# Modulation sums in a two-layer diffusion backbone: folding both condition columns into one tile before TensorE adds over the partitions

## The edit

Each of the 42 later units is now finished in three steps, in the slot after its second half. ScalarE copies the lower 64 partitions (64 to 127) of the latent sum and the upper 64 (0 to 63) of the context sum to the other half of the partitions (ada_move, two copies of 64x384, in ada_rest). VectorE adds them to the sums that lie there already (ada_fold, two additions of 64x384), so that ada_pack holds the latent column folded in partitions 0 to 63 and the context column folded in partitions 64 to 127. TensorE multiplies ada_pack by head_sel, a constant 128x2 tile that has ones for the first half of the partitions in column 0 and for the second half in column 1 (three matmuls for each unit, with ada_pack as the stationary operand and two columns moving), and the sums of both conditions land in six PSUM columns. VectorE adds the bias from there (ada_read, two additions of 128x3). ada_pack and ada_rest lie in the tile rstd, which those slots don't use otherwise. GpSimd and VectorE may write ada_acc anew once the additions are done, and no longer once the transposes are.

```diff
--- before.py
+++ after.py
@@ -115,6 +115,10 @@
                         self.ada[n, g, slot] = len(self.ada_slots)
                         self.ada_slots.append((n, g, slot))
         assert len(self.ada_slots) == parts
+        self.ada_turns = {}
+        for v, (n, g, slot) in enumerate(self.ada_slots):
+            if n >= 0 and v % 2 == 1:
+                self.ada_turns[(n, g, slot + 1) if slot + 1 < GF + KD else (n, g + 1, 0)] = v
         self.ada_after = {}
         for v, (n, g, slot) in enumerate(self.ada_slots):
             at = g * (GF + KD) + slot - 2
@@ -186,7 +190,6 @@
         cond = sb("cond", [P, 2, KD])
         scond = sb("scond", [P, 2, KD])
         eps = sb("eps", [P, 1])
-        ada_sum = sb("ada_sum", [P, 2, UC])
         vec_scale = sb("vec_scale", [P, 2, KD])
         vec_gate = sb("vec_gate", [P, 2, KD])
         neg_max = sb("neg_max", [P, 4])
@@ -198,6 +201,7 @@
         head_inv = sb("head_inv", [P, 12])
         acc = sb("acc", [P, TOK])
         rstd = sb("rstd", [P, TOK])
+        ada_pack, ada_rest = rstd[:, 0:ADA_COLS], rstd[:, ADA_COLS:2 * ADA_COLS]
         work = at[0]
         room = nc.sbuf_usable_end - work
 
@@ -258,6 +262,7 @@
         ada_loaded = [sem("ada_loaded_low"), sem("ada_loaded_high")]
         ada_lat_done, ada_prod_done, ada_ctx_done = sem("ada_lat_done"), sem("ada_prod_done"), sem("ada_ctx_done")
         ada_turned, ada_red_done = sem("ada_turned"), sem("ada_red_done")
+        ada_moved, ada_packed = sem("ada_moved"), sem("ada_packed")
         ada_row_mm, ada_row_read, first_turned = sem("ada_row_mm"), sem("ada_row_read"), sem("first_turned")
         gate_ready = sem("gate_ready")
         silu_done, prod_done, ahi_done, alo_done = sem("silu_done"), sem("prod_done"), sem("ahi_done"), sem("alo_done")
@@ -455,7 +460,7 @@
                     pool.wait_ge(ada_prod_done, u * KD + k + 1)
                     if k == 1:
                         if u > 0:
-                            pool.wait_ge(ada_turned, u)
+                            pool.wait_ge(ada_packed, 2 * u)
                         pool.tensor_tensor(ada_acc[:, 1], ada_tmp[:, 0], ada_tmp[:, 1], ALU.add).then_inc(ada_ctx_done, 2)
                     else:
                         pool.wait_ge(ada_ctx_done, u * KD + k)
@@ -619,6 +624,18 @@
                     if u * KD + k >= 2:
                         act.wait_ge(ada_ctx_done, u * KD + (k - 1))
                     act.activation(ada_tmp[:, k % 2], ada_buf[:, k], ACT.Copy, scale=scond[:, 1, k:k + 1]).then_inc(ada_prod_done, 1)
+
+            def ada_move(v):
+
+                if v is None:
+                    return
+                u = v // 2
+                act.wait_ge(ada_lat_done, (u + 1) * KD)
+                act.wait_ge(ada_ctx_done, (u + 1) * KD)
+                if u > 0:
+                    act.wait_ge(ada_packed, 2 * u)
+                act.activation(ada_rest[0:HD], ada_acc[HD:P, 0], ACT.Copy).then_inc(ada_moved, 1)
+                act.activation(ada_rest[HD:P], ada_acc[0:HD, 1], ACT.Copy).then_inc(ada_moved, 1)
 
             def square(n, d, a, b):
 
@@ -761,12 +778,13 @@
                 for g in range(GROUPS):
                     p0 = s["pairs"] + g * GF
 
-                    def pair(tt, f, pi, nk_next, split=True, v=None):
+                    def pair(tt, f, pi, nk_next, split=True, v=None, turn=None):
 
                         if split:
                             split_hi(tt + 1, 1, KD)
                         else:
                             split_hi(tt + 2, 0, nk_next)
+                        ada_move(turn)
                         ada_products(v, 0, HALF // 2)
                         act.wait_ge(mm_done, tt + 1)
                         if pi > 0:
@@ -781,17 +799,19 @@
                     act.preload_act_table(ACT.Silu)
                     for i in range(GF):
                         pair(t + 2 * i, i, p0 + i, KD if i < GF - 1 else GF, split=i > 0 or g > 0,
-                             v=plan.ada.get((n, g, i)))
+                             v=plan.ada.get((n, g, i)), turn=plan.ada_turns.get((n, g, i)))
                     t += 2 * GF
                     if g == 0:
                         for d in range(KD):
                             split_hi(t + d + 1, (d + 1) % 2, NK[t + d + 1])
+                            ada_move(plan.ada_turns.get((n, g, GF + d)))
                             ada_products(plan.ada.get((n, g, GF + d)), 0, HALF)
                     else:
                         act.preload_act_table(ACT.Sqrt)
                         for d in range(KD):
                             if d < KD - 1:
                                 split_hi(t + d + 1, (d + 1) % 2, NK[t + d + 1])
+                            ada_move(plan.ada_turns.get((n, g, GF + d)))
                             ada_products(plan.ada.get((n, g, GF + d)), 0, HALF)
                             square_after(s, KD, n, d, ow)
                     t += KD
@@ -942,26 +962,34 @@
                 for k in range(v % 2 * HALF + first, v % 2 * HALF + first + count):
                     if k == 0:
                         if u > 0:
-                            dve.wait_ge(ada_turned, u)
+                            dve.wait_ge(ada_packed, 2 * u)
                         dve.tensor_scalar(ada_acc[:, 0], ada_buf[:, 0], scond[:, 0, 0:1], None, ALU.mult).then_inc(ada_lat_done, 1)
                     else:
                         dve.wait_ge(ada_lat_done, u * KD + k)
                         dve.scalar_tensor_tensor(out=ada_acc[:, 0], in0=ada_buf[:, k], scalar=scond[:, 0, k:k + 1],
                                                  in1=ada_acc[:, 0], op0=ALU.mult, op1=ALU.add).then_inc(ada_lat_done, 1)
 
-            def ada_reduce(v):
-
-                if v is None or v % 2 == 0:
+            def ada_fold(v):
+
+                if v is None:
+                    return
+                u = v // 2
+                dve.wait_ge(ada_moved, 2 * u + 2)
+                if u > 0:
+                    dve.wait_ge(ada_turned, u)
+                for c, part in ((0, slice(0, HD)), (1, slice(HD, P))):
+                    dve.tensor_tensor(ada_pack[part], ada_acc[part, c], ada_rest[part], ALU.add).then_inc(ada_packed, 1)
+
+            def ada_read(v):
+
+                if v is None:
                     return
                 u = v // 2
                 dve.wait_ge(ada_turned, u + 1)
+                cols = bass.ds((u + FIRST_UNITS) * UC, UC)
                 for c in range(2):
-                    dve.tensor_reduce(ada_sum[:, c], bank[c][:, 0:ADA_COLS].rearrange("p (n k) -> p n k", k=P), AX.X,
-                                      ALU.add).then_inc(ada_red_done, 1)
-                dve.wait_ge(ada_red_done, u * 4 + 4)
-                for c in range(2):
-                    cols = bass.ds((u + FIRST_UNITS) * UC, UC)
-                    dve.tensor_tensor(modv[:, c, cols], ada_sum[:, c], bias_ada[:, cols], ALU.add).then_inc(ada_red_done, 1)
+                    dve.tensor_tensor(modv[:, c, cols], bank[0][:, 0:2 * UC].rearrange("p (m c) -> p c m", c=2)[:, c], bias_ada[:, cols],
+                                      ALU.add).then_inc(ada_red_done, 2)
 
             def gates(n, layer, stage):
 
@@ -1085,10 +1113,11 @@
                 for g in range(GROUPS):
                     p0 = s["pairs"] + g * GF
 
-                    def pair(tt, f, pi, nk_next, split=True, v=None):
+                    def pair(tt, f, pi, nk_next, split=True, v=None, turn=None):
 
                         if split:
                             split_lo(tt + 1, 1, KD)
+                        ada_fold(turn)
                         ada_lat(v, 0, HALF // 2)
                         split_lo(tt + 2, 0, nk_next)
                         ada_lat(v, HALF // 2, HALF // 2)
@@ -1098,11 +1127,11 @@
                         dve.wait_ge(ahi_done, pi + 1)
                         dve.tensor_tensor(al[:, f, 0:width], atmp[:, 0:width], ah[:, f, 0:width].bitcast(F32),
                                           ALU.subtract).then_inc(alo_done, 1)
-                        ada_reduce(v)
+                        ada_read(turn)
 
                     for i in range(GF):
                         pair(t + 2 * i, i, p0 + i, KD if i < GF - 1 else GF, split=i > 0 or g > 0,
-                             v=plan.ada.get((n, g, i)))
+                             v=plan.ada.get((n, g, i)), turn=plan.ada_turns.get((n, g, i)))
                     t += 2 * GF
                     if g == 0:
                         gates(n, layer, 0 if s["kind"] == "ffn1" else 2)
@@ -1110,12 +1139,14 @@
                         if g < GROUPS - 1 or d < KD - 1:
                             split_lo(t + d + 1, (d + 1) % 2, NK[t + d + 1])
                         v = plan.ada.get((n, g, GF + d))
+                        turn = plan.ada_turns.get((n, g, GF + d))
+                        ada_fold(turn)
                         ada_lat(v, 0, HALF)
                         if g < GROUPS - 1 or d < WHOLE:
```

(18 more changed lines are left out.)

## The program it belongs to

```python
D_MODEL, SEQ, CTX_LEN, DEPTH, D_FF, N_MOD = 1024, 512, 256, 2, 2816, 9

def trunk_layer(h, hc, c, c_ctx, p, ang_row, ang_col, update_ctx):
    mod = (jax.nn.silu(c) @ p['w_ada'] + p['b_ada'])[:, None, :]
    mod_c = jax.nn.silu(c_ctx) @ p['w_ada'] + p['b_ada']
    s1, sc1, g1, s2, sc2, g2, s3, sc3, g3 = jnp.split(mod, N_MOD, axis=-1)
    ...
    h = h + 0.5 * g1 * swiglu(modulate(rms_norm(h, p['g_ffn1']), s1, sc1), p['w1_gate'], p['w1_up'], p['w1_down'])
    ...
    h = h + g2 * o
    h = h + 0.5 * g3 * swiglu(modulate(rms_norm(h, p['g_ffn2']), s3, sc3), p['w2_gate'], p['w2_up'], p['w2_down'])
    ...
```

## Where the time went without the edit

| | before |
|---|---|
| median of three runs | 2835.33 us (2834.63 to 2836.27) |
| profiled execution, its own time | 2834.34 us |
| span of the profiled execution | 2832.6 us |
| PE (TensorE matmul) busy | 2723.1 us, 96% of the span |
| PEld (TensorE weight load) busy | 2325.5 us, 82% |
| DVE (VectorE) busy | 1471.4 us, 52% |
| ACT (ScalarE) busy | 981.8 us, 35% |
| POOL (GpSimd) busy | 767.5 us, 27% |
| granted TensorE clock, mean | 0.99 |
| chain that ended last, by engine | PE 84%, POOL 6%, DVE 4%, issue 2%, ACT 2%, DMA 1% |

### One profiled run, no edit

One profiled execution on the slowest core, in us unless ns is written; L12 is line 12 of the kernel. 1 busy time (PEld: TensorE's weight loads), 2 busy tenths in 40 slices (PEclk: granted clock), 3 DMA queues, 4 the chain that ended last, 5 costly groups with the idle time before them and its releaser, 6 DMA issues.

```text
span 2832.6 us, 37039 instructions
## 1 busy us (share of the span) xinstructions
PE 2723.1 (96%) x15204; PEld 2325.5 (82%) x15204; DVE 1471.4 (52%) x1926; ACT 981.8 (35%) x1503; POOL 767.5 (27%) x570
## 2 busy tenths in 40 slices
PE   6999999999988999999999999999999998999998
PEld 2888888888776888888888888888887777888887
DVE  1656655645288455565552555654225477433333
ACT  2433233324267243333331433332223366422232
POOL 1223422323167312343221132431011256100001
PEclk8999999999999999999999999999999999999999
DMA  5333333313411123333321233332212520233232
GB/s 222 101 108 124 120 103 112 111 54 138 134 36 37 38 100 109 113 127 106 113 91 60 86 113 123 126 97 78 68 59 94 160 60 1 82 97 104 89 99 81
DMA packets 70584, 274.36 MB, mean 97 GB/s; under 512 B 8720, under 2 KB 12048, under 8 KB 69392
## 3 DMA queue, kind: packets, MB, share of 16 engines
q1 hardware_dynamic: 70416, 271.99, 30.0%
HBM read 258.85 MB, written 13.11 MB: 96 GB/s over the span
## 4 chain that ended last, share of the span: by engine, by line
PE 84%; POOL 6%; DVE 4%; issue 2%; ACT 2%; DMA 1%; SPq 1%; POOLq 0%; DVEq 0%; ACTq 0%
PE ring L1337 72%; PE ring L1346 6%; POOL prob L518 4%; PE row L1187 1%; DVE wlo L932 1%; POOL xl L506 1%; PE ring L1296 1%; PE row L1444 1%; DMA q<-qk_parts 1%; ACT whi L609 1%; DVE t L1025 1%; DVE xl L1031 1%; PE row L1261 0%; PE bank L1422 0%; POOL xh L502 0%
## 5 line engine op out<-in xcount | busy, mean ns | idle before, releaser
L1337 PE MATMUL ring<-xh,whi 128*128 128x512 f32 (+1 forms) x2712 | 754.0, 346 | 10.6 <-DVE wlo L932 7.0
L1337 PE MATMUL ring<-xh,wlo 128*128 128x512 f32 (+1 forms) x2712 | 750.4, 345 | 0.0
L1337 PE MATMUL ring<-xl,whi 128*128 128x512 f32 (+1 forms) x2712 | 750.3, 345 | 0.0
L932 DVE TENSOR_TENSOR wlo<-raw,whi 128x1024 fp32r<-128x1024 f32 (+1 forms) x280 | 389.5, 1391 | 507.1 <-ACT whi L609 506.5
L462 POOL TENSOR_TENSOR ada_acc<-ada_acc,ada_tmp 128x384 f32<-128x384 f32 x252 | 335.2, 1330 | 601.7 <-ACT ada_tmp L621 581.0
L1337 PEld LDWEIGHTS ring<-xh,whi 128*128 128x128 f32 x2712 | 428.5, 188 | 77.1 <-issue 8.6
L1337 PEld LDWEIGHTS ring<-xh,wlo 128*128 128x128 f32 x2712 | 428.8, 188 | 66.2
L1337 PEld LDWEIGHTS ring<-xl,whi 128*128 128x128 f32 x2712 | 428.5, 188 | 65.4
L609 ACT ACTIVATE whi<-raw 128x1024 fp32r<-128x1024 f32 (+1 forms) x280 | 314.5, 1123 | 195.2 <-PE ring L1337 185.7
L949 DVE SCALAR_TENSOR_TENSOR ada_acc<-ada_buf,scond,ada_acc 128x384 f32<-128x384 f32 x294 | 353.6, 1203 | 6.9
L1337 PE MATMUL ring<-ah,whi 128*128 128x512 f32 (+1 forms) x1078 | 299.3, 347 | 0.0
(11 more groups left out here) (152 smaller groups left out, 2990.5 us busy)
## 6 DMA issues: line engine op xcount, KB each, us to landing
raw<-w_gu SPq DMA_DIRECT2D x176, 512.0 KB, 3.5
ada_buf<-w_ada SPq DMA_DIRECT2D x84, 768.0 KB, 4.2
raw<-w_down SPq DMA_DIRECT2D x64, 704.0 KB, 4.0
raw<-w_in SPq DMA_DIRECT2D x24, 512.0 KB, 3.6
ada_first<-w_ada SPq DMA_DIRECT2D x6, 1536.0 KB, 10.5
raw<-w_out SPq DMA_DIRECT2D x16, 512.0 KB, 3.7
k<-qk_parts SPq DMA_DIRECT2D x16, 384.0 KB, 6.7
q<-qk_parts SPq DMA_DIRECT2D x8, 576.0 KB, 9.8
```

The lines of the kernel that those rows point to most:

```text
L932: dve.tensor_tensor(wlo[:, slot, 0:nk * P], raw[:, slot, 0:nk * P], whi[:, slot, 0:nk * P].bitcast(F32), ALU.subtract).then_inc(wlo_ready, 1)
L1337: last = pe.matmul(out[:, a:b], w, x[:, k, a:b], start=(i == 0 and m == 0), stop=(i == nk - 1 and m == 2))
```

## A guess before measuring

TensorE was taken to bound the kernel where the change acts; three matmuls at 0.32 to 0.40 us replacing 0.66 us of transposes save 11 to 14.5 us over 42 units: 2835.3 - 13 = 2822.5 us, range 2817.5 to 2828.

## Measured

The kernel needs nearly the same time, 0.50% more.

| | before | after |
|---|---|---|
| median | 2835.89 us (2834.63 to 2840.38, five runs) | 2850.99 us (2846.55 to 2852.60, five runs) |
| ratio to before | | 1.0050, 95% interval 1.0036 to 1.0063 |
| span of the profiled execution | 2832.6 us | 2849.2 us |
| granted TensorE clock, mean | 0.990 | 0.989 |

The changed kernel is 15 us slower. These are lines of the page of the changed kernel: busy time, then groups with busy us, mean ns, idle before and its releaser.

A forecast was written before the change was run, and what follows sets the result against it.

The forecast's parts named there:

- The price put on a two-column matmul: TensorE at a unit's end: one matmul by head_sel takes 0.105 us, three 0.32 us, or 0.40 with a dearer handover.
- 11 to 14.5 us: TensorE's sums over 42 units: total saving from three matmuls replacing six transposes, 0.26 to 0.34 us for a unit.
- a fixed pace: TensorE's products around the sums: no change of their pace was considered, and no size was given for one.
- The other engines kept off the path: ScalarE has room for about 1 us a unit; VectorE's work stays about even, its 2.8 us waits exceeding fold and wait.
- the similar row: Profile rows pricing the new work: ScalarE copies nearly 0.5 us each, VectorE additions from PSUM at most 0.55 us each.
- The way to be slower that the prediction named: VectorE's fold, waiting for ScalarE, delays the next weights' split 0.6 us per unit: 25 us against 13 saved, 2847 us.

## Afterwards

### Why the prediction was wrong

Forecast was 2822.5 us, faster by 13; measured were 2850.99 against 2835.89, slower by 15. Two steps failed.

**The price put on a two-column matmul was about half of what it is.** The prediction took twelve records that last 1.26 us until the next product, called them twelve matmuls, and had 0.105 us for one. The loop that issues them runs over 768 / 128 = 6 blocks: the twelve records were six matmuls, 0.21 us each. In the changed kernel it shows again: 42 units x 3 = 126 matmuls left 252 records, and a unit's three matmuls take 0.56 us in the chain, 0.19 each. Six transposes leave six records and take 0.66. From the first instruction of the sums to the next product it is 0.58 us, where six transposes needed 0.57. So nothing was saved, where 11 to 14.5 us had been put. The Trainium skill's page "FP8 and Floating Point Precision", section "TensorE Precision Notes", says that true FP32 takes four passes through the array. The trace shows two records, 0.11 us apart, for a matmul of two columns, and one for a transpose of the same type; it does not count passes.

**The products around the sums were taken to run at a fixed pace.** This is the main cause of the loss. The gate and up products run at one of two paces at the same granted clock of 1.00. Between the sums of two units TensorE works through four gate and up tiles, 192 records; they mostly take 33.29 us in the kernel before and 34.03 in the changed one. Unit to unit that is 34.59 us in place of 33.94, and 0.64 of the 0.65 us are pace: a tile took 8.48 us from start to start in place of 8.32. By the starts of the same products, the three stages that hold the units grew by 15.3 of the 16.6 us that the profiled span grew, and between down tiles a unit took 23.8 us in both. TensorE's busy time grew by 17.0 us with the same number of records, and no wait of TensorE grew by more than about a microsecond. The prediction gave this no term: it took only the sums themselves and the waits to be able to change.

**That TensorE's sequence brings it, and not the folding, is shown for the pace by splitting the change.** With the folding and the old six transposes the products ran at the faster pace in 23 of 25 places directly behind a unit's sums, mostly 33.28 us for 192 records, and the profiled span was 2832.8 us. With the old sums of ScalarE, GpSimd and VectorE and three two-column matmuls in place of the transposes they ran at 34.02 us, at the faster pace in none of 25 such places, and the kernel took 2850.50 us against 2832.87, the whole loss. The two-column matmuls put behind the six transposes of the old kernel brought 34.03 us too, and 45 us in all: 28 for the matmuls (a unit between down tiles took 24.49 us instead of 23.82, 42 x 0.67), which leaves 17 for the pace. By the medians the split is less clean: with folding and six transposes the kernel was still 0.26% slower than the kernel before (2840.25 us against 2832.87), where the whole change cost 0.50%. Its profiled execution was the fastest of ten, so its trace does not show what cost the others that time.

**The other engines kept off the path, nearly as forecast.** The copies took 0.53 us, where the similar row had 0.49, and the additions 0.55, as the similar row had said. TensorE waited 7.1 us for split weights ahead of the gate, up and down products after, 7.0 before. VectorE still waited 253.1 us for TensorE ahead of its gate products. The way to be slower that the prediction named, a fold that holds up the next weights, gave 2847 us, near the measured time, but by a mechanism that did not occur. The time agreed by chance.

**What stays open.** What picks the pace is not known. It is not the kind of the last instruction: with three transposes of the folded sums as a unit's only interruption the pace stayed slow in 25 of 26 runs, with one more transpose ahead of the two-column matmuls it was 33.40 us in some units and 34.03 in the next. Nor is it the kind of interruption alone: in the kernel before, the six transposes left the products at the slower pace in one place of 26 (33.91 us), and behind a wait for VectorE of about 1 us they ran at the slower pace in the kernel before (34.16 us) and once at the faster in the changed one (33.52 us, 33.24 from first to last start). It may be a matter of when the products start again, but six transposes and the two-column matmuls hold them up for nearly the same time (0.57 and 0.58 us), and no run varied that time alone. Whether the folding costs a few microseconds by itself, or the pace differed in the executions that were not profiled, was not settled. The clock does not account for these 7 us: at a mean granted clock of 0.989 the kernel with folding and six transposes had spans of 2836.4 to 2837.9 us and the kernel before 2830.6 to 2831.7.

### What to carry to other kernels

Price an instruction by the loop that issues it, and set its count beside the count of records: a factor of two there makes a saving vanish. Where an engine is busy for 96% of the span, look at the length of a long unchanged run of its instructions before and after; 2% in the pace of 192 records outweighed everything that the change saved. To see which part of a change is at fault, run each half alone: here the kernel with the two-column matmuls alone was 0.6% slower, the one with the folding alone 0.3%. And profile an execution near the median: the trace of the fastest of ten could not show where those 0.3% went.

### What the runs showed of the hardware

In the gate and up tiles a stream of products of 512 and 256 columns, with a weight load for each, held one of two paces at the granted clock of 1.00: 8.32 or 8.48 us for a tile of 48 records from start to start, in every such tile of the three feed-forward stages that hold units, in all eight traces. Only the first tile behind an interruption took up to 0.09 us more. For 192 records that is 33.29 or about 34.0 us in the chain. A stream kept its pace over weights, tiles and PSUM tiles until something interrupted it or the down tiles began, where three products took 1.05 us whichever pace had gone before. Six transposes nearly always led to the faster pace (25 of 26 times in the kernel before), the two-column matmuls alone to the slower (25 of 25 in the changed kernel), and a wait for VectorE to either (0.90 us from the last start to the next one ahead of a slow stretch, 0.97 ahead of a fast one).

The Trainium skill's page "TensorE: Matmul & The Clock Gate", section "Back-to-back issue gap", gives N / 2.4 + 2.5 ns as the isolated gap of a matmul of N columns when warm, 216 ns for 512 and 109 ns for 256. As an estimate by that page, 192 records, half of each kind, would take 31.2 us. Both paces of this case are longer, 33.3 and 34.0 us.
